# Sixteen more expert tiles held in an expert layer, their up products run between scatter groups

### Which function is being tuned?

```python
def peer(h, w_q, sub_keys, u_tab, v_tab):     # 16384 experts = 128 x 128 pairs of keys
    q = (xc @ w_q).reshape(T, 8, 2, 128)
    s = einsum('thcd,hcnd->thcn', q, sub_keys)
    sv, si = top_k(s, 16)
    comb = sv[:, :, 0, :, None] + sv[:, :, 1, None, :]
    cv, ci = top_k(comb.reshape(T, 8, 256), 16)
    eidx = i1 * 128 + i2                      # i1, i2: the keys that ci picks
    w = softmax(cv)
    a = gelu(einsum('td,thkd->thk', xc, u_tab[eidx])) * w
    return einsum('thk,thkd->td', a, v_tab[eidx])
```

### Which lines change?

`HELD` stays 40, and `EXTRA` = 16 further tiles are held, 56 in all. Their up products are cut in quarters (`column_quarter`, 6 matmuls), and one quarter follows each scatter group on TensorE, so that a tile takes four groups. The first extra tile is split at the end of the stage before; the others inside the scatter stage, their high halves on ScalarE behind two groups of each four and their low halves on GpSimd behind two. The gelu of an extra tile goes in two pieces, and VectorE multiplies the piece that covers tokens already scattered (`weigh_extra`); for later tokens the row of `W` is treated as held. GpSimd takes a second one-hot row in every fourth group, and ScalarE none in that group. The weighted one-hot rows get a third buffer. VectorE reads the index row (`iota`) from a copy in PSUM. The loops of the stage are written out in full. `held_downs` takes 56 tiles, `gated_mlp` 72; the order of the weight tiles in memory follows.

```diff
@@ -58,6 +58,8 @@
 PH, PK, PTOP = 8, 128, 16
 ON_VECTOR, ON_GPSIMD, ON_SCALAR = (0, 1), (2,), (3,)
 HELD = 40
+EXTRA = 16
+KEPT = HELD + EXTRA
 PAIRS = ((0, 1, 16), (1, 2, 8), (3, 2, 4), (5, 3, 2), (8, 8, 1))
 N_PAIRS = sum(na * nb for _, na, nb in PAIRS)
 WARM, WARM_LN = 22, 24
@@ -129,16 +131,16 @@
 
         eng.wait_ge(self.used, 2 * n + 2 + 2 * more)
 
-    def split_hi(self, act, n, i=0):
+    def split_hi(self, act, n, i=0, halves=(0, 1)):
         act.wait_ge(self.landed[n % RING], 16 * (n // RING + 1) + 16 * i)
-        for half in range(2):
+        for half in halves:
             if not known(i) or n >= 2:
 
                 act.wait_ge(self.used, 2 * n + half - HALVES + 1 + 2 * RING * i)
             act.activation(self.part(n, half, 0), self.raw(n, half), ACT.Copy).then_inc(self.hi_done, 1)
 
-    def split_lo(self, v, n, i=0):
-        for half in range(2):
+    def split_lo(self, v, n, i=0, halves=(0, 1)):
+        for half in halves:
             v.wait_ge(self.hi_done, 2 * n + half + 1 + 2 * RING * i)
             v.tensor_tensor(self.part(n, half, 1), self.raw(n, half), self.part(n, half, 0).bitcast(F32),
                             ALU.subtract).then_inc(self.lo_done, 1)
@@ -763,6 +765,20 @@
 
 
     act.activation(k.stat[:, 41:42], k.eps[:, 0:1], ACT.Sqrt)
+
+
+def column_quarter(k, pe, n, out, quarter):
+
+    half = quarter // 2
+    if quarter % 2 == 0:
+        k.w.wait_split(pe, n, half)
+    for kc in (2 * quarter, 2 * quarter + 1):
+        q = kc % (KC // 2)
+        last = products(pe, out, lambda lo: k.w.part(n, half, lo)[:, q * P:(q + 1) * P],
+                        lambda lo: k.hT[:, lo, kc, :], start=kc == 0, stop=kc == KC - 1)
+    if quarter % 2:
+        last.then_inc(k.w.used, 1)
+    return last
 
 
 def column_product(k, pe, n, out, i=0, columns=None):
@@ -2182,7 +2198,11 @@
     sm = big[:, 21760:21792]
     W = big.rearrange("p (i t) -> p i t", i=PK)
     one1 = k.tmp[:, 0, :].rearrange("p (g q i) -> p g q i", g=2, q=4)
-    one2 = k.tmp[:, 1, :].rearrange("p (g q i) -> p g q i", g=2, q=4)
+    BUFS = 3
+
+    def one2(g):
+        own = k.third[:, :] if g % BUFS == 2 else k.tmp[:, 1, (g % BUFS) * 512:(g % BUFS) * 512 + 512]
+        return own.rearrange("p (q i) -> p q i", q=STEP)
 
     func = ACT.Gelu_apprx_tanh
     project_columns(k, 16, lambda act, f, ps: act.activation(qT[:, f, :], ps, ACT.Copy),
@@ -2191,6 +2211,7 @@
 
     with stage(k, "scored stored dve maxed exped picked turned " + HELD_SEMS) as (s, block):
         beside = HeldUps(k, HELD, func, W[:, PK - HELD:, :], 6, s)
+        extra = k.w.take(1)
 
         @block.sync
         def _(sp):
@@ -2199,6 +2220,8 @@
         @block.gpsimd
         def _(pool):
             beside.lo_parts(pool, 0, HELD_POOL)
+            pool.wait_ge(k.w.lo_done, 2 * (beside.first + HELD))
+            k.w.split_lo(pool, extra)
 
         @block.tensor
         def _(pe):
@@ -2230,6 +2253,7 @@
             act.wait_ge(s["maxed"], 1)
             act.activation(cv, cv, ACT.Exp).then_inc(s["exped"], 1)
             beside.scalar(act, HELD_EXP, HELD)
+            k.w.split_hi(act, extra)
 
         @block.vector
         def _(v):
@@ -2321,99 +2345,144 @@
 
     def tokens(g, rows):
 
-        return W[:, rows, 4 * g:4 * g + 4] if known(g) else W[:, rows, bass.ds(g * 4, 4)]
-
-    with stage(k, "first second_v second_p second_a far scattered act_stored weighted") as (s, block):
+        return W[:, rows, STEP * g:STEP * g + STEP]
+
+    def whole_from(e):
+
+        return min(groups, STEP * e + 5)
+
+    def unheld(g):
+
+        return PK - HELD - sum(whole_from(e) <= g for e in range(EXTRA))
+
+    def on_gpsimd(g):
+        return (2, 3) if g % 4 == 0 else (2,)
+
+    def on_scalar(g):
+        return () if g % 4 == 0 else (3,)
+
+    def with_scalar(g):
+
+        return sum(len(on_scalar(n)) for n in range(g + 1))
+
+    k.w.take(EXTRA - 1)
+    with stage(k, "placed first second_v second_p second_a far scattered act_stored weighted extra_done extra_gelu extra_weighted") as (s, block):
+        iota = k.ps[:, 7, 0:P]
+
+        def bank(e):
+            return k.ps[:, 4 + e % 3, 0:T]
+
+        def scattered(g):
+            return k.ps[:, g % 4, :].rearrange("p (q i) -> p i q", q=STEP)
+
         @block.sync
         def _(sp):
             k.w.stream(sp)
 
-        def second(eng, g, b, qs):
+        def second(eng, src, g, qs):
             for q in qs:
-                t = g * 4 + q
-                last = eng.tensor_scalar(one2[:, b, q, :], k.iota[:, :], pick_at(1, t), pick_at(2, t), ALU.is_equal, ALU.mult)
+                t = g * STEP + q
+                last = eng.tensor_scalar(one2(g)[:, q, :], src, pick_at(1, t), pick_at(2, t), ALU.is_equal, ALU.mult)
             return last
 
         @block.vector
         def _(v):
-            def group(g, j, i):
-                b = j % 2
-                if not known(g) or g >= 2:
-
+            def weigh(g):
+                v.wait_ge(s["act_stored"], g + 1)
+                dst = tokens(g, slice(unheld(g), PK))
+                v.tensor_tensor(dst, dst, scattered(g)[:, unheld(g):, :], ALU.mult).then_inc(s["weighted"], 1)
+
+            def weigh_extra(e):
+
+                v.wait_ge(s["extra_gelu"], e + 1)
+                v.wait_ge(s["act_stored"], whole_from(e))
+                dst = W[:, PK - HELD - 1 - e, 0:STEP * whole_from(e)]
+                v.tensor_tensor(dst, dst, bank(e)[:, 0:STEP * whole_from(e)], ALU.mult).then_inc(s["extra_weighted"], 1)
+
+            v.tensor_copy(iota, k.iota[:, :]).then_inc(s["placed"], 1)
+            v.wait_ge(s["placed"], 1)
+            for g in range(groups):
+                if g >= 2:
                     v.wait_ge(s["scattered"], g - 1)
-                t4 = k.pickT[:, 0, 4 * g:4 * g + 4] if known(g) else k.pickT[:, 0, bass.ds(g * 4, 4)]
-                v.tensor_tensor(one1[:, b], bc(k.iota[:, :].unsqueeze(1), [P, 4, P]), bc(t4.unsqueeze(2), [P, 4, P]),
+                t4 = k.pickT[:, 0, STEP * g:STEP * g + STEP]
+                v.tensor_tensor(one1[:, g % 2], bc(iota.unsqueeze(1), [P, STEP, P]), bc(t4.unsqueeze(2), [P, STEP, P]),
                                 ALU.is_equal).then_inc(s["first"], 1)
-                second(v, g, b, ON_VECTOR).then_inc(s["second_v"], 1)
-                if not known(g) or g >= 2:
-                    weigh(g - 2, (j - 2) % 4)
-
-            def weigh(g, j):
-
-                v.wait_ge(s["act_stored"], g + 1)
-                dst = tokens(g, slice(PK - HELD, PK))
-                v.tensor_tensor(dst, dst, k.ps[:, j, :].rearrange("p (q i) -> p i q", q=4)[:, PK - HELD:, :],
-                                ALU.mult).then_inc(s["weighted"], 1)
-            rounds(v, groups, 4, group)
+                second(v, iota, g, ON_VECTOR).then_inc(s["second_v"], 1)
+                if g >= 2:
+                    weigh(g - 2)
+                if g >= 7 and g % 4 == 3:
+                    weigh_extra((g - 7) // 4)
             for g in (groups - 2, groups - 1):
-                weigh(g, g % 4)
+                weigh(g)
+            weigh_extra(EXTRA - 1)
 
         @block.gpsimd
         def _(pool):
-            def group(g, j, i):
-                b = j % 2
-                if not known(g) or g >= 2:
-                    pool.wait_ge(s["scattered"], g - 1)
-                second(pool, g, b, ON_GPSIMD).then_inc(s["second_p"], 1)
-
             for g in range(groups):
-                group(g, g % 4, 0)
+                if g >= BUFS:
+                    pool.wait_ge(s["scattered"], g - BUFS + 1)
+                second(pool, k.iota[:, :], g, on_gpsimd(g)).then_inc(s["second_p"], 1)
+                if g % 4 in (1, 2) and g // 4 + 1 < EXTRA:
+                    k.w.split_lo(pool, extra + g // 4 + 1, 0, (g % 4 - 1,))
 
         @block.tensor
         def _(pe):
-            def group(g, j, i):
-                b = j % 2
+            for g in range(groups):
+                e = g // 4
                 pe.wait_ge(s["second_v"], g + 1)
                 pe.wait_ge(s["second_p"], g + 1)
-                pe.wait_ge(s["second_a"], g + 1)
-                if not known(g) or g >= 4:
+                pe.wait_ge(s["second_a"], with_scalar(g))
+                if g >= 4:
 
                     pe.wait_ge(s["weighted"], g - 3)
-                for q in range(4):
-                    last = pe.matmul(k.ps[:, j, q * P:(q + 1) * P], one2[:, b, q, :], one1[:, b, q, :],
+                for q in range(STEP):
+                    last = pe.matmul(k.ps[:, g % 4, q * P:(q + 1) * P], one2(g)[:, q, :], one1[:, g % 2, q, :],
                                      start=True, stop=True)
                 last.then_inc(s["scattered"], 1)
-            rounds(pe, groups, 4, group)
+                if g % 4 == 0 and e >= 3:
+
+                    pe.wait_ge(s["extra_weighted"], e - 2)
+                column_quarter(k, pe, extra + e, bank(e), g % 4)
 
         @block.scalar
         def _(act):
-
-            def group(g, j, i):
```

(61 more changed lines are left out.)

### What did one profiled run look like?

How to read it: one execution, slowest core, us unless ns; L and a number is a source line. 1 busy time by engine, 2 the same in 40 slices (tenths; PEclk the granted TensorE clock), 3 DMA queues, 4 the chain that set the end, 5 groups by cost and what they waited for, 6 DMA issues and landing times. The chain is left out here.

```text
span 3451.9 us, 61987 instructions
## 1 busy us (share of the span) xinstructions
PE 3229.2 (94%) x19398; PEld 2832.7 (82%) x19398; DVE 2312.8 (67%) x4645; ACT 1830.5 (53%) x3848; POOL 1187.0 (34%) x1216
## 2 busy tenths in 40 slices
PE   7997899998899998998899999998889889999997
PEld 7987898998589976897778888887579868888886
DVE  8965687888578562597656666665558785566666
ACT  6556545447544554456545555554555574455554
POOL 2234021225112003186653333310306786333332
PEclk9998999999999999999999999998899999999999
DMA  5540587884177553451355555544044315555554
GB/s 181 180 151 13 184 324 273 305 328 141 61 258 296 177 182 114 143 178 54 103 177 191 187 192 186 192 166 162 7 142 163 116 40 192 176 188 189 188 190 156
DMA packets 163280, 590.80 MB, mean 171 GB/s; under 512 B 18628, under 2 KB 19268, under 8 KB 162888
## 3 DMA queue, kind: packets, MB, share of 16 engines
q1 hardware_dynamic: 143984, 521.95, 45.0%
q10 hardware_dynamic: 19160, 67.18, 5.1%
HBM read 588.00 MB, written 1.06 MB: 171 GB/s over the span
## 5 line engine op out<-in xcount | busy, mean ns | idle before, releaser
L143 DVE TENSOR_TENSOR parts<-ring,parts 128x512 fp32r<-128x512 f32 x1752 | 1196.8, 710 | 489.6 <-ACT parts L138 464.5
L138 ACT ACTIVATE parts<-ring 128x512 fp32r<-128x512 f32 x1930 | 1157.4, 627 | 513.5 <-PE ps L319 487.7
L319 PE MATMUL ps<-hT,parts 128*128 128x256 f32 x8640 | 1078.9, 286 | 40.6 <-DVE parts L143 19.3
L319 PEld LDWEIGHTS ps<-hT,parts 128*128 128x128 f32 x8640 | 1066.9, 195 | 57.2 <-DVE parts L143 27.7
L319 PE MATMUL ps<-parts,gatedT 128*128 128x512 f32 x4128 | 987.9, 392 | 7.6 <-DVE parts L143 7.6
L319 PEld LDWEIGHTS ps<-parts,gatedT 128*128 128x128 f32 x4128 | 772.7, 189 | 163.9 <-POOL gatedT L1073 7.9
L1229 POOL TENSOR_TENSOR gatedT<-acted,iota 128x256 fp32r<-128x256 f32 x264 | 207.6, 786 | 1371.6 <-PE ps L319 1152.8
L788 PE MATMUL ps<-hT,parts 128*128 128x512 f32 x1408 | 514.2, 399 | 8.0 <-DVE parts L143 8.0
L791 PE MATMUL ps<-hT,parts 128*128 128x256 f32 x1408 | 367.7, 282 | 0.0
L143 POOL TENSOR_TENSOR parts<-ring,parts 128x512 fp32r<-128x512 f32 x178 | 227.8, 1304 | 371.2 <-ACT parts L138 370.8
L788 PEld LDWEIGHTS ps<-hT,parts 128*128 128x128 f32 x1408 | 266.0, 189 | 66.0 <-DVE parts L143 9.5
(11 more groups left out here) (348 smaller groups left out, 2619.0 us busy)
## 6 DMA issues: line engine op xcount, KB each, us to landing
ring<-wts SPq DMA_DIRECT2D x965, 512.0 KB, 3.4
big<-mod_wts ACTq DMA_DIRECT2D x112, 512.0 KB, 4.8
big<-rows SPq DMA_DIRECT2D x15, 512.0 KB, 5.3
big<-mod_bias ACTq DMA_DIRECT2D x14, 512.0 KB, 4.3
big<-mod_rows SPq DMA_DIRECT2D x4, 512.0 KB, 4.9
big<-peer_keys SPq DMA_DIRECT2D x2, 1024.0 KB, 4.8
x<-x_in SPq DMA_DIRECT2D x1, 1024.0 KB, 4.9
big<-s_bc ACTq DMA_DIRECT2D x4, 256.0 KB, 3.1
```

Of the source, the lines that this page charges most:

```text
L138: act.activation(self.part(n, half, 0), self.raw(n, half), ACT.Copy).then_inc(self.hi_done, 1)
L143: v.tensor_tensor(self.part(n, half, 1), self.raw(n, half), self.part(n, half, 0).bitcast(F32), ALU.subtract).then_inc(self.lo_done, 1)
L319: last = pe.matmul(out, a(x), b(y), start=start and x + y == 0, stop=stop and x == 1)
```

### How fast was the old version?

| | before |
|---|---|
| time, median of 3 runs | 3452.18 us (3449.54 to 3452.47) |
| the profiled execution's own time | 3454.03 us |
| span of the profiled execution | 3451.9 us |
| TensorE matmuls busy | 3229.2 us (94%) |
| VectorE busy | 2312.8 us (67%) |
| ScalarE busy | 1830.5 us (53%) |
| GpSimd busy | 1187.0 us (34%) |
| granted TensorE clock, mean | 0.973 of full speed |

### Did it help?

The kernel now needs 1.7% less time.

The changed kernel took 3394.11 us (median of 4 runs, 3392.46 to 3395.27) against 3452.16 us for the kernel before: a ratio of 0.9833, 95% interval 0.9817 to 0.9848, or 58 us less. The forecast was 3418 us, with a range of 3394 to 3454 us: the measured time lies on the lower bound. The span of the profiled execution fell from 3451.9 to 3393.5 us, at the same mean granted clock of 0.973.

A forecast was written before the change was run, and what follows sets the result against it. The scatter stage was taken as bound by VectorE before, with GpSimd the tight one after. Per layer, 27 us more there against 44 fewer saved 17, 34 in both: from 3452 to 3418 us, range 3394 to 3454.

The forecast's parts named there:

- What removing the tiles saves: Up-and-down stage of each expert layer: sixteen tiles go from 5.54 us to 2.78 us as held downs, 44 us less.
- VectorE's and GpSimd's new load: Scatter stage: VectorE about 95 us; GpSimd 133 us at its rates before, taken as 105 to 120 us.
- what the scatter groups cost TensorE: Scatter stage: TensorE needs 76 + 47 = 123 us without waits, 112 to 123 with overlap; stage about 119 us.
- The strongest way to the slow side: Scatter stage: GpSimd slows and needs 161 us, kernel 3502 us; chance of slower by over 0.2%: 0.10.

### Why the direction was right and the forecast gain too small

**The main cause.** The gain comes from idle TensorE time in the scatter stage that is now filled. In each expert layer sixteen tiles left the up-and-down stage, which became 88.8 us shorter, and came back as held down products for 42.4 us. Their up products went between the scatter groups and made that stage only 13.1 us longer in the first layer and 15.6 in the second. With the same work done, but the up products behind the scatter groups instead of between them, the kernel took 3463.88 us against 3394.11 interleaved (and 3452.75 for the kernel before in the same series), and the stage 144.2 us against 108.7. TensorE now sets the stage's pace: with two of every six matmuls of the up products left out, the stage became 3.7 us shorter in the first layer and 4.4 in the second.

**The second condition.** The filling pays only because VectorE reads the index row from a copy in PSUM. With VectorE's reads of that row put back to SBUF the kernel took 3453.71 us, no different from before: GpSimd, which now also splits weights, was busy 70.00 of 70 us, at 1.12 us a one-hot row and 1.53 a half split instead of 0.80 and 1.29, and the stage was 137.8 us long. The Trainium skill, "SBUF — State Buffer", section "SBUF: two separate sides", says that VectorE and GpSimd share a pair of ports as an exclusive lock, which a VectorE operation takes in a two-port mode or with two SBUF inputs; the comparison of the first key's rows has two SBUF inputs when the index row lies in SBUF, and one when it lies in PSUM. The trace agrees: with the row in SBUF durations jump between 0.78 and some 1.3 us on GpSimd, and up to 1.31 on VectorE; with it in PSUM they stay within 783 to 840 and 396 to 406 ns. VectorE's rows of the second key changed their source in the same edit (0.337 us from SBUF, 0.401 from PSUM), and no run moves one without the other, so the share of each in holding GpSimd up is open.

**What removing the tiles saves: right.** The prediction had 44 us a layer; 88.8 - 42.4 = 46.4 us was measured in the first. (Its time for an up-and-down tile, 300 us / 54, is 5.56 us and not 5.54, which changes the sum by less than 0.3 us.)

**VectorE's and GpSimd's new load: right in kind, a little off in size.** VectorE was named as what bounded the stage before, and was forecast at about 95 us after; it was busy 101.4 of 106.6. Of the 6 us over the forecast, 128 x (0.401 - 0.366) = 4.5 come from its one-hot rows, 0.401 us from PSUM and 0.366 on average before. GpSimd was forecast at 105 to 120 us; its 80 rows and 30 half splits took 80 x 0.797 + 30 x 1.287 = 102. At its old rates it was forecast at 133 us, and the kernel with the index row in SBUF comes near that sum (135), though by 1.12 us a row and 1.53 a half split where the forecast had 1.17 and 1.31. The forecast took part of that slowness to remain, but the rows ran at 0.797 us, close to the shortest of the kernel before, 0.793.

**The step that failed: what the scatter groups cost TensorE.** The prediction added the busy time of the one-hot matmuls before, 76 us or 1.19 a group, to 47 us of up products, made 112 to 123 us of it for overlap, and took 119 for the stage where before it was 92: 27 us more. In the steady stretch a group and its quarter of an up product take 1.60 us, 64 x 1.60 = 102 us. The eight one-hot matmuls cost 0.81 us of that (start of the first to start of the next up product), not 1.19: 52 us in 64 groups where the sum had 76. The six of the up product cost 0.80, 51 us where the sum had 47. The busy time of a group that stands alone is 1.16 us; between up products its record is 1.06 us long, and the next matmul starts 0.25 us before that record ends. So the sum of busy time counted what a following matmul would have hidden. The Trainium skill, "Perfetto Trace Analysis", section "Tensor Engine Instruction (MATMUL, LD_WEIGHTS)", adds that the profiler estimates the end of a matmul record from the instruction's size and doesn't observe it. The trace fits that in that the distances between starts gave the cost: 0.81 and 0.80 us where the records are 1.06 and 0.96 long. The stage was thus forecast to grow 11 to 14 us too much in each layer (27 instead of 13.1 and 15.6), about the 24 us between 3418 and 3394; the 2.4 us a layer that the moved tiles saved beyond the forecast and the 2 us named below cancel. With 3394.11 us the kernel fell on the lower bound of the range, 3394 to 3454, and that it did not fall below is luck.

**A small cost that was not foreseen.** The first one-hot matmul comes 2 us later behind the routing (6.78 instead of 4.79 us). It stays with the index row in SBUF (7.7 us) and with the up products moved behind the groups (6.8), so neither is its cause. The trace points to the first extra split: GpSimd ends it at 1580.90 us, behind the routing's other work, the stages are separated by a barrier, and the first work of the scatter stage starts at 1582.23, where before it started at 1579.84. It wasn't tried apart.

**The strongest way to the slow side** was GpSimd held up by VectorE, at 1.3 us a row and 1.9 a half split, with 3502 us. It is a real mechanism, and the kernel with the index row in SBUF has it in part (1.12 and 1.53 us), where it costs 59.6 us, the whole gain and no more. With the copy in PSUM no row was held up.

### What carries over to other kernels?

An engine that waits in short gaps between small pieces of work can be filled with pieces as small, placed between them: six matmuls between two groups, not sixteen tiles behind all of them (3394 against 3464 us). Read what a group of matmuls costs from the distance of starts in a stretch without waits, not from the sum of busy time where the groups stand apart. Before giving GpSimd more to do beside VectorE, look at whether its instructions have two durations (0.79 and 1.33 us for the same operation in the kernel before); if they do, an operand of VectorE moved to PSUM can be worth trying, even though it makes VectorE's own instruction slower. Here it was worth 59.6 us.

### What did the runs show of the hardware that was not expected?

- VectorE's one-hot row from PSUM takes 0.40 us, from SBUF 0.34; of the two interleaved kernels that differ in this, the one with the slower reads is the faster by 59.6 us.
- The same row from PSUM took 0.47 us on average where the groups ran with nothing between them, and 0.40 where up products lay between them.
- A third buffer of one-hot rows changed nothing (3392.26 us with two, 3394.11 with three).
- Six matmuls of the up product take 0.80 us between two one-hot groups, but 46.31 / 64 = 0.72 us when the up products run alone. Interleaving costs TensorE 0.08 us a quarter, 5 us a layer. Its weight loads are busy all of the time in both (96.00 of 96 us and 46.00 of 46).
